# Chunked recurrence on one core: the state product two inverse levels later, and the raw products ordered by row half

## The edit

In `raw` the loop over row halves becomes the outer one and the loop over head pairs the inner one. `state_product` of the chunk before moves from level 2, behind `y_part`, to level 4, between `inv_x` and `inv_w`; `next_state` on VectorE moves from level 2 to level 4 likewise. Since the bank 5 is now written by `mean` before it is by `state_product`, `mean` waits for the reader of the state's product with the operands (`z_ready`) in place of `s_ready`, and `state_product` waits for the centring of its own chunk's round.

```diff
             def mean(i):
                 if i < 4:
                     pe.wait_ge(y_read, 8)
-                    pe.wait_ge(s_ready, 8 + i)
+                    pe.wait_ge(z_ready, 8 + i)
...
-                for m in range(4):
-                    for e in range(2):
+                for e in range(2):
+                    for m in range(4):
                         last = pe.matmul(four(e, P)[:, m], bk[rows(e), c % 2, m], ra[c % 3][rows(e), m], start=True,
                                          stop=True)
                 last.then_inc(raw_mm, 1)
...
             def state_product(c):
                 pe.wait_ge(z_ready, c + 1)
-                if 8 <= c < 12:
-                    pe.wait_ge(d_ready, c - 7)
+                if 7 <= c < 11:
+                    pe.wait_ge(d_ready, c - 6)
...
                         if l == 2 and c >= 1:
                             y_part(c - 1)
-                            state_product(c - 1)
                         if l == 3 and c + 1 < C:
                             raw(c + 1)
+                        if l == 4 and c >= 1:
+                            state_product(c - 1)
                         inv_w(c, l)
...
-                        if l == 2 and c >= 1:
-                            next_state(c - 1)
                         if l == 3 and 8 <= c < 12:
                             centre(c - 8)
                         if l == 3 and c + 1 < C:
                             masked(c + 1)
+                        if l == 4 and c >= 1:
+                            next_state(c - 1)
```

## The computation

```python
def rwkv7_step(state, inp):
    r_t, w_t, k_t, v_t, kk_t, a_t = inp
    sa = jnp.einsum('bhvk,bhk->bhv', state, -kk_t)
    state = (state * w_t[:, :, None, :] + sa[..., None] * (kk_t * a_t)[:, :, None, :]
             + v_t[..., None] * k_t[:, :, None, :])
    y = jnp.einsum('bhvk,bhk->bhv', state, r_t)
    return state, y
...
    _, y = lax.scan(rwkv7_step, s0, (tm(rh), tm(wh), tm(kh), tm(vh), tm(kk), tm(ah)))
    y = y.transpose(1, 0, 2, 3)
    mean = jnp.mean(y, axis=-1, keepdims=True)
    var = jnp.mean(jnp.square(y - mean), axis=-1, keepdims=True)
    y = (y - mean) * lax.rsqrt(var + GN_EPS)
```

## The kernel as it stood

| | |
|---|---|
| median of 3 runs | 2838.05 us (2836.01 to 2838.87) |
| profiled execution | 2838.87 us, span 2836.6 us |
| granted TensorE clock, mean of the span | 0.973 |
| PE busy | 2660.6 us (94%) |
| DVE busy | 1457.7 us (51%) |
| ACT busy | 1031.7 us (36%) |
| 2520 to 2540 us: PE / DVE / ACT busy | 19.20 / 12.15 / 8.12 us |
| 2640 to 2660 us: PE / DVE / ACT busy | 18.96 / 15.47 / 9.90 us |

### Profiler output for the unedited kernel

The page is one execution under the profiler, slowest core; times in us unless marked ns, Lnnn a source line. Parts: engine busy times, 40 slices in busy tenths (PEclk is TensorE's granted clock), DMA queues, the critical chain, the costliest instruction groups (busy, mean ns, idle before and its releaser), DMA issues. The chain is left out here.

```text
span 2836.6 us, 43705 instructions
## 1 busy us (share of the span) xinstructions
PE 2660.6 (94%) x18134; PEld 2072.4 (73%) x18134; DVE 1457.7 (51%) x2264; ACT 1031.7 (36%) x1903; POOL 460.8 (16%) x377
## 2 busy tenths in 40 slices
PE   7999999999899999999998989799999898799988
PEld 5887777778688888888886868666756566688866
DVE  7254443345765333553335563445575448556765
ACT  2142233324354333343333443234444343344421
POOL 3311111100000000000000000211111042456554
PEclk9999999999999999999999989899999999899989
DMA  4201111235222222222231226221110151100032
GB/s 155 75 31 37 38 53 64 81 116 190 94 100 93 89 103 91 89 101 92 89 108 71 90 79 250 97 75 42 46 45 29 77 188 61 61 18 18 3 120 103
DMA packets 45940, 238.36 MB, mean 84 GB/s; under 512 B 4272, under 2 KB 4400, under 8 KB 24240
## 3 DMA queue, kind: packets, MB, share of 16 engines
q1 hardware_dynamic: 37968, 209.35, 20.6%
q10 hardware_dynamic: 7776, 26.22, 2.4%
HBM read 205.40 MB, written 30.15 MB: 83 GB/s over the span
## 5 line engine op out<-in xcount | busy, mean ns | idle before, releaser
L355 PE MATMUL ps<-parts,parts 128*128 128x512 f32 (+2 forms) x7896 | 1816.8, 390 | 55.0 <-POOL parts L336 14.8
L355 PEld LDWEIGHTS ps<-parts,parts 128*128 128x128 f32 x7896 | 1451.9, 190 | 413.1 <-issue 43.3
L336 DVE TENSOR_TENSOR parts<-ring,parts 128x1024 fp32r<-128x1024 f32 x221 | 271.8, 1233 | 241.9 <-ACT parts L320 240.9
L320 ACT CAST parts<-ring 128x1024 fp32r<-128x1024 f32 x242 | 251.4, 1043 | 172.9 <-PE ps L355 137.2
L336 POOL TENSOR_TENSOR parts<-ring,parts 128x1024 fp32r<-128x1024 f32 x85 | 210.3, 2481 | 539.9 <-DVE parts L320 478.2
L1800 POOL TENSOR_TENSOR phase_data<-phase_data,stream 128x512 f32<-128x512 f32 x12 | 16.8, 1405 | 1273.0 <-PE ps L1376 1273.0
L714 DVE TENSOR_TENSOR_SCAN stream<-stream 128x513 f32<-128x513 f32 (+3 forms) x96 | 94.4, 983 | 197.6 <-ACT stream L623 197.4
L1100 DVE TENSOR_TENSOR parts<-phase_data,parts 128x512 fp32r<-128x512 f32 (+1 forms) x110 | 76.9, 700 | 181.4 <-ACT parts L1035 169.6
L1551 ACT ACTIVATE stream<-stream,phase_data 128x640 f32<-128x640 f32 (+7 forms) x128 | 93.2, 729 | 127.6 <-DVE phase_data L1734 127.6
L1366 PE MATMUL ps<-parts,parts 128*128 128x512 f32 x168 | 85.5, 509 | 26.5 <-DVE phase_scratch L1603 9.6
L1453 PE MATMUL ps<-constants,stream 128*128 128x128 f32 x528 | 89.6, 288 | 10.1 <-ACT stream L1562 6.7
(11 more groups left out here) (309 smaller groups left out, 3054.6 us busy)
## 6 DMA issues: line engine op xcount, KB each, us to landing
ring<-in_weights SPq DMA_DIRECT2D x159, 1024.0 KB, 4.9
raw_keep<-phase_scratch SPq DMA_DIRECT2D x21, 256.0 KB, 2.0
normed<-gates_keep ACTq DMA_DIRECT2D x1, 4096.0 KB, 14.1
stream<-in_xT ACTq DMA_DIRECT2D x2, 2048.0 KB, 9.4
x_keep<-stream ACTq DMA_DIRECT2D x1, 4096.0 KB, 17.1
h_keep<-parts SPq DMA_DIRECT2D x1, 4096.0 KB, 17.9
parts<-h_keep SPq DMA_DIRECT2D x1, 4096.0 KB, 15.0
out_T<-stream SPq DMA_DIRECT2D x16, 256.0 KB, 2.1
```

The lines of the kernel that those rows point to most:

```text
L320: cast(self.hi(p), self.whole(p)).then_inc(self.k.hi_ready, 1)
L336: g.tensor_tensor(self.lo(p), self.whole(p), self.hi(p).bitcast(F32), ALU.subtract).then_inc(self.k.lo_ready, 1)
L355: last = pe.matmul(out, a, b, start=i == 0 and a is ah and b is bh, stop=i == len(pairs) - 1 and a is al)
```

## Forecast, written ahead of the run

The prediction took each chunk of the recurrence as one chain through TensorE, VectorE and ScalarE. It summed 2838 + 2.5 (raw's order less the level 2 gain) + 3 (late chunks) to about 2843 us, between 2833 and 2853 us.

## On the chip

Run time went up by 0.55%.

The changed kernel takes 2852.3 us (2851.97 to 2852.83), 14.5 us more than before: the ratio is 1.0055, 95% interval 1.0043 to 1.0067. It is slower by about half a per cent, a small difference that is clear of the noise.

What follows compares the result with a forecast made beforehand.

Steps and rivals of the forecast that it cites:

- Raw in the new order costs 0.6 to 0.8 us more: Recurrence, raw's sixteen records: one half after the other adds 0.6 to 0.8 us to 1.16 us, on the chain.
- The state product gives back about 0.5 us at level 2: Level 2, between y_part and the inverse products: taking the product away gives back about 0.5 us in each of 15 chunks.
- The state product costs almost nothing at level 4: Level 4, between inv_x and inv_w: TensorE waits for ScalarE's copies, so almost nothing is charged in a plain chunk.
- The state's update on VectorE (next_state) adds 3 us, in some four late chunks, and nothing elsewhere: Level 4 on VectorE, late chunks (9 to 15): 0.7 us more in some four chunks gives +3 us.
- The multiplication takes 0.42 us: VectorE's next_state: two instructions of about 0.42 us, the multiplication being the second.
- The sum: Whole kernel: +0.15 us a chunk, about +2.5 us in 16, and +3 us in late chunks, about 2843 us.
- The way to a faster kernel (2831 us): Recurrence: raw stays at 1.16 us, VectorE's queue absorbs next_state, 15 times 0.5 us gained; chance of faster 0.14.

## Looking back

### Why the forecast had the right sign and a third of the size

Forecast was 2843 us, 5 us more than before; measured were 2852.3 us, 14.5 us more, just inside the range of 2833 to 2853 us. The main cause of the measured outcome is two costs of about equal size in the recurrence's chain. One is the order of raw, the products of the chunk's operands, by row half (alone: 7.3 us more, ratio 1.0025). The other is the move of the state's product and update towards the end of the chunk (alone: 7.1 us more over the sixteen chunks; 11.4 us in the whole time, ratio 1.0035, with 3.9 us of the profiled execution's excess behind the last of the copies, where its clock was lower). The forecast had the first cost right and took the second, in a plain chunk, for a gain of 0.5 us; it was a loss of 0.57.

- **Raw in the new order costs 0.6 to 0.8 us more: right in kind, a little too high.** The sixteen records took 1.71 instead of 1.16 us, 0.55 us more, and with this order alone a plain chunk went from 15.13 to 15.69 us. From the start of raw to the next product it is 1.64 us for 16 records, 0.10 us for one, where it was 0.07. The reason given was that records of the same half can't overlap. The times fit that, but don't prove it, since the halves also write different PSUM banks and the new order stops alternating these too. The Trainium skill, TensorE: Matmul & The Clock Gate, "Part 3: Packing small matmuls — row/col tiling", says that matmuls in different row groups of the array run at the same time; this trace agrees, with 1.16 against 1.71 us.
- **The state product gives back about 0.5 us at level 2: right.** Level 2's inv_w (the second product of a level of the inverse; inv_x is the first) followed y_part directly in the changed kernel, at 2523.35 against 2522.74 for the start of y_part's second half, 0.61 us; before, with the state product between, it was 1.08 us.
- **The state product costs almost nothing at level 4: wrong, a step that failed.** It costs 0.56 us in a plain chunk: from the start of inv_x to the start of inv_w it is 1.37 us, and was 0.81. The reading was that TensorE waits there between inv_x and inv_w for ScalarE's copies. But inv_x runs in two halves, and in the 0.82 us of its row the wait lies between them, for VectorE's addition of the second half; by the time the second half has been issued, ScalarE has copied the first. In the changed kernel ScalarE's two copies took 0.65 us from 2528.56 on, so that the first was about to end when the product began at 2528.83; it filled next to no gap, and inv_w(4) started 0.61 us after it. With the multiplication in the state's update left out, a chunk is only 0.07 us longer than with the order alone: the gain at level 2 and the loss at level 4 cancel.
- **The state's update on VectorE (next_state) adds 3 us, in some four late chunks, and nothing elsewhere: near in size there, but the step failed where it put the plain chunks at nothing.** It was priced as time in VectorE's queue only. In the plain chunks it costs latency: at level 2 the new state was ready some 5 us before the next product that reads it, at level 4 it is the last thing that this product waits for. Leaving out the multiplication took 0.5 us off a plain chunk and 5.6 us off the kernel. In the late chunks the queue was on the chain as forecast: with the move alone the twelfth to the fifteenth chunk took 3.2 us more. That the sum came near 3 us is in part luck, for the ninth to the eleventh cost nothing (the tenth took 17.73 us against 17.79), and 1.8 us of it are the fifteenth's.
- **The multiplication takes 0.42 us: wrong at the new place.** It took 0.98 us in most chunks, since it now runs beside GpSimd's products for the levels, which start when the masks have been copied. With GpSimd made to wait it took 0.42 us. The Trainium skill, SBUF — State Buffer, "SBUF: two separate sides", says that a VectorE instruction with two SBUF inputs and a GpSimd instruction that reads SBUF exclude each other on a shared port pair; by that rule the addition, with one input in PSUM, isn't touched, and the trace agrees: 0.42 us beside the same products. How much of the 0.5 us is due to this is open, as GpSimd's delay brought a wait of its own: the chunk fell by 0.07 us only.
- **The sum.** Per plain chunk 0.15 us was forecast and 1.12 us measured. Read from start to start of TensorE's rows, these are 0.55 us more in raw, 0.47 less at level 2, 0.56 more at level 4, 0.61 more from the last inv_w to the next chunk's first transposes, where the wait for the state lies, and 0.13 less in between, where VectorE's masks and ScalarE's copies of them no longer stand in the way. The forecast had the first two of these terms, and neither the loss at level 4 nor the wait at the end.
- **The way to a faster kernel (2831 us)** needed the order to cost nothing; the order alone cost 7.3 us.

### What to carry to other kernels

Before filler work is moved into a gap, find where inside a stretched row the wait lies: a row of sixteen records that starts early and is long because of a wait between its halves offers no room behind it. When work is moved later, ask what reads its result and how far ahead it was ready, not only whether the engine has time; here a state update left 5 us of slack for none. Keep matmuls of half the rows alternating between the halves (and, as here, their banks), and look at what GpSimd does at the new place of a VectorE instruction with two SBUF inputs.

### What the runs showed that I had not expected

A 128x256 fp32 multiplication on VectorE went from 0.42 to 0.98 us beside GpSimd, more than double, while an addition of the same size with one PSUM input stayed at 0.42 us. And the costs of the two parts of the change added up to a tenth of a microsecond over the sixteen chunks: 7.4 and 7.1 us alone, 14.6 us together, though the whole times of the runs, in which the clock differs, do not show it as cleanly (7.3 and 11.4 us alone, 14.5 together).
